# Two-layer hybrid diffusion backbone: order of the output tiles, place of one weight split, home of the second layer's rotary tables

## The diff under test

In the output phases of the feed-forward part the first two tiles are no longer taken chunk by chunk side by side; the first tile alone waits for the hidden chunks one by one, and the second follows it. The phase of `wout` and the first input phase keep the two tiles side by side. In the first layer the split of the third weight tile (index 2) is put ahead of `gate_bounds` and of modulation pair 0 on both engines, and each modulation pair follows the split of a tile (pair 7 now stands behind the split of tile 9). In the second layer the rotary tables, the turning matrix and the attention mask are loaded into context columns of `u_t` that this layer leaves unused, after the load of projection tile 3; the first layer loads them as before.

```diff
+        rope_cos = [in_two(sw_cs[:, 0]), u_t[:, QA:QA + 2, LAT:TOK]]
+        rope_sin = [in_two(sw_cs[:, 1]), u_t[:, UB:UB + 2, LAT:TOK]]
+        rope_turn = [sw_r[:], u_t[:, QS, LAT:LAT + P]]
+        na_mask_l = [na_m[:], u_t[:, QS, LAT + P:TOK].rearrange("p (b c) -> p b c", b=4)]
...
                 sp.wait_ge(mix_done, MIXERS * l + 1)
-                sp.dma_start(sw_r[:], rotm).then_inc(rope_ld, 16)
-                sp.dma_start(sw_cs[:], rope).then_inc(rope_ld, 16)
-                sp.dma_start(na_m[:], namask).then_inc(na_mask, 16)
+                if l == 0:
+                    sp.dma_start(sw_r[:], rotm).then_inc(rope_ld, 16)
+                    sp.dma_start(sw_cs[:], rope).then_inc(rope_ld, 16)
+                    sp.dma_start(na_m[:], namask).then_inc(na_mask, 16)
                 for cb in range(2):
                     bias_table(l, cb)
+
+            def last_tables():
+
+
+                sp.dma_start(rope_turn[1], rotm).then_inc(rope_ld, 16)
+                rows = rope.rearrange("p k (b t) -> p k b t", b=2)
+                sp.dma_start(rope_cos[1], rows[:, 0]).then_inc(rope_ld, 16)
+                sp.dma_start(rope_sin[1], rows[:, 1]).then_inc(rope_ld, 16)
+                sp.dma_start(na_mask_l[1], namask).then_inc(na_mask, 16)
...
+                if l:
+                    stream(first, 2 * TP[l]["proj"] + RING + 1)
+                    last_tables()
+                    first = 2 * TP[l]["proj"] + RING + 1
                 stream(first, first_out)
...
                 for b in range(N_ALONE):
-                    split_hi(g0 + b + 2)
+                    if l or b:
+                        split_hi(g0 + b + 2)
                     project(l, b)
...
                     pre_norm(TOK, lambda c: act.wait_ge(x_ld[2 * c // NC], 16))
-
+                    split_hi(2)
                     act.wait_ge(consts_done, 2)
...
-            def product_phase(g0, n, rhs_hi, rhs_lo, kc, T, ready=None, order=range(NC)):
-
-
-                if ready:
-                    side_by_side(g0, rhs_hi, rhs_lo, kc, T, ready, order[:kc])
-                for b in range(2 if ready else 0, 2 * n):
+            def product_phase(g0, n, rhs_hi, rhs_lo, kc, T, begin=0, ready=None):
+
+
+                for b in range(begin, 2 * n):
                     pe.wait_ge(w_lo_done, 2 * g0 + b + 1)
                     pe.wait_ge(bank_free[b % 2], b // 2 + (g0 + 1))
                     for k in range(kc):
+                        if ready and b == 0:
+                            ready(k)
                         mm = passes(2 * g0 + b, k, rhs_hi, rhs_lo, T, k == 0, k == kc - 1)
                     mm.then_inc(blk_done, 1)
...
-                product_phase(tp["wout"], N_OUT // 2, h_hi, h_lo, NC, T, chunks_split(1), MIX_ORDER)
+                side_by_side(tp["wout"], h_hi, h_lo, NC, T, chunks_split(1), MIX_ORDER)
+                product_phase(tp["wout"], N_OUT // 2, h_hi, h_lo, NC, T, 2)
...
-                    product_phase(tp["in", p], kc, h_hi, h_lo, NC, T, None if p else ready)
-                    product_phase(tp["out", p], N_OUT // 2, hid_hi, hid_lo, kc, T,
+                    if p == 0:
+                        side_by_side(tp["in", p], h_hi, h_lo, NC, T, ready, range(NC))
+                    product_phase(tp["in", p], kc, h_hi, h_lo, NC, T, 0 if p else 2)
+                    product_phase(tp["out", p], N_OUT // 2, hid_hi, hid_lo, kc, T, 0,
                                   lambda k: pe.wait_ge(hid_lo_done, done + k + 2))
...
-                dve.wait_ge(rope_ld, 32 * (l + 1))
+                dve.wait_ge(rope_ld, 16 * (2, 5)[l])
...
                 for b in range(N_ALONE):
                     split_lo(2 * g0 + b + 2)
-                    if l == 0 and b < N_ALONE - 1:
-                        ada_pair(b + 1)
+                    if l == 0:
+                        if b == 0:
+                            gate_bounds()
+                        ada_pair(b)
...
                 pre_norm(l, SH1, SC1, G_PRE_MIX, TOK)
-                if l == 0:
-                    ada_pair(0)
-                    gate_bounds()
                 projections(l)
```

More of the change, by code:

```diff
@@ L265, in hybrid_kernel, with in_two @@
         sw_r = at("sw_r", [P, P], F32, u_at, QD * CH + 10240)
+        def in_two(row):
+            return row.rearrange("p (b t) -> p b t", b=2)
+        rope_cos = [in_two(sw_cs[:, 0]), u_t[:, QA:QA + 2, LAT:TOK]]
+        rope_sin = [in_two(sw_cs[:, 1]), u_t[:, UB:UB + 2, LAT:TOK]]
+        rope_turn = [sw_r[:], u_t[:, QS, LAT:LAT + P]]
+        na_mask_l = [na_m[:], u_t[:, QS, LAT + P:TOK].rearrange("p (b c) -> p b c", b=4)]
         def pair(name, shape, *homes):
@@ L950, in attention_prepared @@
                 pe.wait_ge(hg_rs[0], l + 1)
-                pe.wait_ge(rope_ld, 32 * (l + 1))
+                pe.wait_ge(rope_ld, 16 * (2, 5)[l])
                 for n, blk in enumerate((KS, QS, QS + 1)):
@@ L954, in attention_prepared @@
                         pe.wait_ge(rope_d, 3 * l + n - 1)
-                    pe.matmul(ps[2][:, 512 * (n % 2):512 * (n % 2) + LAT], sw_r[:], u_t[:, blk, 0:LAT], start=True,
+                    pe.matmul(ps[2][:, 512 * (n % 2):512 * (n % 2) + LAT], rope_turn[l], u_t[:, blk, 0:LAT], start=True,
                               stop=True).then_inc(rope_p, 1)
@@ L1307, in band_bias @@
                     v = na_b[:, 4 * (cb % 2) + h].rearrange("p (r c) -> p r c", c=BAND)
-                    m = na_m[:, cb].unsqueeze(1).to_broadcast([P, ROWS, BAND])
+                    m = na_mask_l[l][:, cb].unsqueeze(1).to_broadcast([P, ROWS, BAND])
                     r = na_r[:, cb % 2].rearrange("p (r h c) -> p r h c", r=ROWS, h=4)[:, :, h]
@@ L1325, in attention_prepared @@
                         dve.wait_ge(rope_d, 3 * l + n)
-                    dve.tensor_tensor(sw_t[:, 0], ps[2][:, 512 * (n % 2):512 * (n % 2) + LAT], sw_cs[:, 1], ALU.mult)
-                    link(dve.tensor_tensor(sw_t[:, 1], u_t[:, blk, 0:LAT], sw_cs[:, 0], ALU.mult))
+                    dve.tensor_tensor(in_two(sw_t[:, 0]), in_two(ps[2][:, 512 * (n % 2):512 * (n % 2) + LAT]), rope_sin[l],
+                                      ALU.mult)
+                    link(dve.tensor_tensor(in_two(sw_t[:, 1]), in_two(u_t[:, blk, 0:LAT]), rope_cos[l], ALU.mult))
                     dve.tensor_tensor(u_t[:, blk, 0:LAT], sw_t[:, 0], sw_t[:, 1], ALU.add).then_inc(rope_d, 1)
```

## What the kernel has to compute

```python
for l in range(DEPTH):                                   # DEPTH = 2
    sh1, sc1, gt1, sh2, sc2, gt2 = split(silu(c) @ w_ada[l] + b_ada[l], 6)     # the same from c_ctx for context
    u  = modulate(rms_norm(x, g_pre_mix[l]), sh1, sc1) @ w_in[l]
    uc = modulate(rms_norm(h_ctx, g_pre_mix[l]), csh1, csc1) @ w_in[l]
    o_a = neighbourhood_attention(...)
    o_b = fourier_mix(ub) @ w_fnet[l]
    o_c = sliding_window_gqa(axial_rope(qs, ...), axial_rope(ks, ...), ...)
    od  = hgrn2_bidir(silu(qd), fdf, fdb, iv, lb_all[0, l], lb_all[1, l], ...)
    mix = concatenate([o_a, o_b, o_c, o_d]) @ w_out[l]
    x = x + gt1 * rms_norm(mix, g_post_mix[l])
    ffn = (silu(a) * gt) @ w_ffn_out[l]                  # a, gt = split(modulate(rms_norm(x)) @ w_ffn_in[l], 2)
    x = x + gt2 * rms_norm(ffn, g_post_ffn[l])
    if l < DEPTH - 1:
        ...                                              # the context tokens go through the same steps
return x
```

## Where the time went without the edit

| what | value |
|---|---|
| time, median of 3 runs | 1828.03 us (1827.79 to 1828.91) |
| span of the profiled execution | 1827.1 us |
| PE (TensorE matmul) busy | 1685.2 us, 92% |
| DVE (VectorE) busy | 978.7 us, 54% |
| ACT (ScalarE) busy | 597.7 us, 33% |
| chain that ended last: share of PE | 85% |
| chain that ended last: share of the products of line 837 | 72% |
| loads of `raw`, from issue to landing, median | 3.6 us |

### One profiled run, no edit

How to read it: one execution, slowest core, us unless ns; L and a number is a source line. 1 busy time by engine, 2 the same in 40 slices (tenths; PEclk the granted TensorE clock), 3 DMA queues, 4 the chain that set the end, 5 groups by cost and what they waited for, 6 DMA issues and landing times.

```text
span 1827.1 us, 24671 instructions
## 1 busy us (share of the span) xinstructions
PE 1685.2 (92%) x10460; PEld 1497.1 (82%) x10460; DVE 978.7 (54%) x1627; ACT 597.7 (33%) x802; POOL 147.2 (8%) x190
## 2 busy tenths in 40 slices
PE   2699998999799999999999979899899799999996
PEld 1599987679599999999999959796677587887874
DVE  7987756841566544655554372753762632233334
ACT  2325423742432222221122142542462422232231
POOL 1010001004000000000000400000203000000003
PEclk9799999999899999999999989999999899999998
DMA  8261225012134334333432202113402132322322
GB/s 339 82 205 57 94 75 112 28 70 70 46 104 129 115 126 138 116 127 127 135 109 91 81 12 70 58 47 84 101 18 81 47 94 94 101 92 93 102 83 104
DMA packets 80798, 176.22 MB, mean 96 GB/s; under 512 B 38976, under 2 KB 39520, under 8 KB 80688
## 3 DMA queue, kind: packets, MB, share of 16 engines
q1 hardware_dynamic: 66864, 122.70, 21.9%
q0 software_dynamic: 13824, 51.94, 8.4%
HBM read 172.52 MB, written 2.10 MB: 96 GB/s over the span
## 4 chain that ended last, share of the span: by engine, by line
PE 85%; DVE 8%; DMA 3%; ACT 2%; issue 1%; SPq 0%; DVEq 0%; ACTq 0%
PE psum L837 72%; PE psum L1000 2%; PE psum L1011 2%; PE psum L1034 2%; DMA ada_0a<-in_adaT 1%; DVE f_t L1291 1%; PE psum L1065 1%; DMA raw<-in_wstream 1%; DVE x L1295 1%; PE psum L923 1%; PE psum L888 1%; DVE tmp L1269 1%; DVE s_sb L1367 1%; DVE psum L1601 1%; DMA x<-in_xT 1%
## 5 line engine op out<-in xcount | busy, mean ns | idle before, releaser
L837 PE MATMUL psum<-h_hi,w_hi 128*128 128x384 f32 (+1 forms) x1872 | 560.1, 359 | 33.4 <-DVE h_lo L1276 26.9
L837 PE MATMUL psum<-h_lo,w_hi 128*128 128x384 f32 (+1 forms) x1872 | 547.6, 352 | 0.0
L837 PE MATMUL psum<-h_hi,w_lo 128*128 128x384 f32 (+1 forms) x1872 | 547.2, 352 | 0.0
L1185 DVE TENSOR_TENSOR w_lo<-raw,w_hi 128x1024 fp32r<-128x1024 f32 x194 | 240.9, 1242 | 548.2 <-ACT w_hi L589 547.0
L837 PEld LDWEIGHTS psum<-h_hi,w_hi 128*128 128x128 f32 x1872 | 342.2, 190 | 63.1 <-issue 34.1
L589 ACT ACTIVATE w_hi<-raw 128x1024 fp32r<-128x1024 f32 x194 | 205.5, 1059 | 481.9 <-DMA raw<-in_wstream 481.6
L837 PEld LDWEIGHTS psum<-h_lo,w_hi 128*128 128x128 f32 x1872 | 346.0, 190 | 20.5 <-issue 1.7
L837 PEld LDWEIGHTS psum<-h_hi,w_lo 128*128 128x128 f32 x1872 | 345.6, 190 | 19.9
L1198 DVE CUSTOM_DVE_ANT_0 psum<-ada_w,c_b 128x1024 f32<-128x1024 f32 x144 | 177.3, 1231 | 10.2 <-DMA ada_w<-in_adaT 2.5
L837 PE MATMUL psum<-hid_hi,w_hi 128*128 128x384 f32 (+1 forms) x528 | 159.6, 356 | 10.0 <-DVE tmp L1238 7.9
L837 PE MATMUL psum<-hid_lo,w_hi 128*128 128x384 f32 (+1 forms) x528 | 158.6, 354 | 0.0
(11 more groups left out here) (174 smaller groups left out, 1462.3 us busy)
## 6 DMA issues: line engine op xcount, KB each, us to landing
raw<-in_wstream SPq DMA_DIRECT2D x196, 512.0 KB, 3.6
ada_w<-in_adaT POOLq DMA_DIRECT2D x80, 512.0 KB, 4.1
ada_0a<-in_adaT SPq DMA_DIRECT2D x6, 1024.0 KB, 14.6
x<-in_xT POOLq DMA_DIRECT2D x4, 1536.0 KB, 10.7
na_r<-in_rpb SPq DMA_DIRECT2D x64, 64.0 KB, 3.6
ada_0b<-in_adaT SPq DMA_DIRECT2D x2, 1024.0 KB, 19.2
out_xT<-x SPq DMA_DIRECT2D x4, 512.0 KB, 2.8
sw_m<-in_swamask SPq DMA_DIRECT2D x2, 960.0 KB, 6.8
```

The source lines that it names most:

```text
L837: mm = pe.matmul(ps[u][:, at:at + hi - lo], w[:, slot, k], r[:, k, lo:hi], start=first, stop=last)
L1185: dve.tensor_tensor(w_lo[:, k % RING].rearrange("p c n -> p (c n)"), raw[:, k % RING], w_hi[:, k % RING].rearrange("p c n -> p (c n)").bit ...
```

## Forecast, written ahead of the run

The prediction took TensorE to bound the kernel; removed idle time of 4.5, 9.5 and 3.5 us summed to 17.5 us, from 1828.0 to 1810.5 us, with a range of 1806 to 1817 us.

## Timing with the edit

The edit saved 1.4% of the run time.

The kernel after the change takes 1803.58 us (median of 4 runs, 1801.22 to 1804.82), the kernel before 1828.47 us beside it (1827.79 to 1829.32). The ratio is 0.9859 with a 95% interval of 0.9847 to 0.9872: 24.9 us less. The forecast was 1810.5 us with a range of 1806 to 1817 us, so the direction was right and the gain was larger than the range allowed.

The account below looks back on a forecast made before the run.

Parts of the forecast that it names:

- TensorE bounds the kernel: Whole kernel: TensorE is busy for 92% of the span, so what counts is its idle time taken away.
- First step: Start of layer one: third tile's split put first removes TensorE's 4.9 us wait; counted as 4.5 us.
- mostly fit: Layer one: displaced modulation pair's extra 5 us of VectorE work mostly fits, as VectorE later idles 2.74 us.
- Second step: Six output phases: first tile needs only the free bank, removing second-bank waits and addition costs; 9.5 of 10.1 us.
- Third step: Layer two's rotary tables: loaded long before, removing TensorE's 4.1 us wait; counted as 3.5 us.
- The sign of the correction: Behind the rotary-table wait: VectorE's steps and the attention's start may take back some of 4.1 us; 3.5 us counted.
- The strongest way to end slower: Displaced modulation pair delays the recurrence's first steps, and last hidden chunk comes late in output phases; then about 1833 us.

Follow-up runs that it names:

- The longer filling: Kernel before plus unread 128 x 384 matmuls, ten ahead of layer one's third tile and eight ahead of layer two's rotary-table wait; 1827.29 us, ratio 0.9996.

## Review

### Why the forecast had the direction right and the gain too small

**What decided the outcome.** The time fell by 24.9 us because waits of TensorE in three places went (ahead of the output phases' first and fourth tiles, ahead of the third weight tile, ahead of the rotary step), and the stretches at half clock that had followed two of them went too. The output phases were the largest part. With one part alone each, the kernel took 14.2 us less (output phases), 5.9 us less (rotary tables) and 3.8 us less (third tile's split), 23.9 us in all by the medians, near the 24.9 us of the three together. By the ratios of all runs it is 21.8 of 25.8 us; the difference lies within the intervals, and whether the parts help each other was not settled. The traces show 19 us less idle time of TensorE (92.1 to 73.1 us); the rest, 8.7 us of the 27.7 us between the profiled executions, is matmuls that ran at full clock or without a slow restart.

**The step that failed.** The forecast took the rows of waits for the whole price of a wait. Of the 7.4 us that it fell short, the output phases make 4.7 us and the rotary tables 2.4 us; the third tile, forecast 0.7 us too high, takes some back, and about 1 us belongs to no part alone.

**TensorE bounds the kernel; its idle time is what counts.** Right, but not all that counts. The forecast summed durations of waits only. TensorE's granted clock was 0.50 (1.2 GHz) in the stretch from 80.7 to 87.5 us, around the end of the 4.9 us wait, and in that from 1271.9 to 1275.3 us, right behind the 4.1 us wait. With useless matmuls put into these two waits, which left the third tile at 83.56 us where it had been at 83.54 us, the clock stayed at 1.00 and the kernel took 4.1 us less (ratio 0.9973, 0.9963 to 0.9984). In the profile of that kernel, 1.8 us of it stand behind the third tile and 1.6 us behind the rotary step. A wait of TensorE here has a second price that stands in no row of the waits. The Trainium skill, "TensorE: Matmul & The Clock Gate", Part 1, says that the hardware sets this clock by how busy TensorE has been recently; by that rule, the traces agree, with 0.50 behind the empty waits and 1.00 behind the filled ones.

**First step: the third tile, forecast 4.5 us.** With the split of the third tile put first, the wait for it was to go, and the modulation pair that this displaces was to cost little. The wait of 4.9 us went wholly, and the clock gave 1.8 us more behind it. That the displaced pair would "mostly fit" was half right. With this part alone, TensorE then waited 2.4 us in the recurrence for VectorE's `hd`, where it had not waited before, and the median fell by 3.8 us (0.9 to 4.4 us by the interval). In the whole change that wait was 0.6 us, because TensorE came to the recurrence with a lead of 5.9 us over the kernel before and not 7.7 us (the lead is how much earlier the same matmul starts); behind it the leads were 5.2 and 5.1 us. The size was near by luck: a gain of the clock that was left out and a loss that was only named as a risk about cancel.

**Second step: the output phases, forecast 9.5 us. This is the term that was mis-sized most: it measured 14.2 us** (ratio 0.9926, 0.9913 to 0.9940, with this part alone). The mechanism was right: the first tile starts on the free bank, and the last hidden chunk is there when it is reached; the idle time of TensorE before the output matmuls fell from 10.0 us to 0. But the rows of waits, 10.1 us, were taken for the whole price. Counted from start to start of matched matmuls, the first tiles gave 9.4 us and the third and fourth tiles 4.3 us, against waits of 7.9 and 1.8 us there: when two tiles end together, each of the six phases also stalls at its third tile (0.2 to 0.5 us), and matmuls behind a stall take longer. In the last phase, where a portion has six chunks only, the wait for VectorE's addition at the fourth tile went as well. A further 1.6 us in the two profiles is a half-clock stretch (granted clock 0.50) at 1773.7 us that only this one profile of the kernel before has, behind a wait of 1.8 us where the kernels that kept the output phases as they were show 1.2 to 1.4 us; so part of the distance between the two profiles comes from one execution and not from the change.

**Third step: the rotary tables, loaded early, forecast 3.5 us, measured 5.9 us** (ratio 0.9970, 0.9960 to 0.9981, with this part alone). The forecast took off 0.6 us from the 4.1 us wait for steps behind it that might take some back. They took nothing: the lead over the kernel before rose by 4.4 us at the rotary step and by 1.6 us more behind it, where the clock was 1.00 in place of 0.50. The sign of the correction was wrong, since the clock's share was left out.

**The range.** Its lower end, 1806 us, left 4.5 us below the likeliest value. The clock alone, about 4 us for two waits, would have filled that. The rows to foresee it were there: the granted clock can be read for the stretch behind each wait.

**The strongest way to end slower.** This was the recurrence waiting for VectorE, which did happen (0.6 us, and 2.4 us with the split alone), and hidden chunks that come late in the output phases, which did not happen: TensorE's idle time before these matmuls is 0.0 us.

**What stays open.** Idleness of TensorE brought the half clock in the two waits that were filled, but not each such wait brings it: with the split alone changed, the wait for the rotary tables was 3.2 us long and the clock behind it stayed at 1.00, while it fell behind unfilled waits of 3.6 to 4.9 us. Which waits do, in which execution, was not settled. In the kernel before, a half-clock stretch lies at the attention's start in layer two (1299.2 to 1306.0 us), and the kernel after has none and gains 2.3 us there, though the short waits ahead of it (1.9, 1.6, 1.4 and 0.8 us) are the same in both. It stayed in the profiles of all five kernels tried, so no part alone removes it, and whether it is the parts together or chance was not settled. In the other direction, the kernel after lost 1.2 us, in its profile, to a longer half-clock stretch at the start of layer two's feed-forward part.

### What to carry to other kernels

Price a wait of the bounding engine by the start-to-start distance of the work around it and not by the wait's row alone, and look at the granted clock right behind it: if it is at half, the cost of the slower matmuls belongs to the wait and comes back with it. Side-by-side tiles are for operands that arrive slowly; where only the last chunk is late, as in these output phases, they make the phase wait for both banks and then give up both tiles at the same moment, and one tile behind the other was better here. Moving work of another engine out of the way once is free only until the next point at which the two engines meet, so look at how early the other engine gets there.

### What the runs showed of the hardware that was not expected

- Useless matmuls in two waits made the kernel faster by 4.1 us (1824.50 against 1828.55 us). The longer filling, which ran past the waits, gave no measurable gain (ratio 0.9996), though five of its eleven runs took 1824.2 to 1825.3 us.
- The half clock came behind waits of 4.9 and 4.1 us in the kernel before, but also, in its profile, behind one of 1.8 us and behind a row of waits of 0.8 to 1.9 us, and the stretch behind the 1.8 us wait was missing in every other profile, also in those of kernels that kept this wait, where it was 1.2 to 1.4 us long. Whether the length of the wait or chance decided there was not settled. The mean granted clock of one and the same kernel varied, from 0.974 to 0.978 in 24 runs of the kernel before, so the stretches are not the same in every execution. With the split alone changed, the time ran from 1818.97 to 1828.58 us. The Trainium skill, "TensorE: Matmul & The Clock Gate", Part 1, says that the number of slow matmuls at the start of one kernel varies from run to run. The trace agrees: the first half-clock stretch ended at 63.6 us in the kernel before and at 62.4 to 66.0 us in the other profiles.
- A wait costs more than its own length: at a granted clock of 1.00, the first matmul behind one took 0.41 us in place of 0.33 us with 384 columns, and 0.47 us in place of 0.39 us with 512 columns.
- The same load of the rotary tables took 4.3 to 7.0 us from issue to landing in five profiles that issue it at this place, so the wait behind it was 3.2 us in one and 4.4 us in another.
